# A hybrid attention and state space encoder block on 8 cores: the projection stage rebuilt

## Chip, cores and metric

The kernel runs on one Trainium2 chip with 8 NeuronCores, one program on all of them. There are 4 sequences of 4096 tokens; each pair of cores takes one, and each core of a pair produces 2048 of its tokens (the second core gets the sequence reversed). Nothing is exchanged between cores. The metric is the device time of the slowest core in microseconds. Engines are called PE (TensorE), DVE (VectorE), ACT (ScalarE), POOL (GpSimd) and SP (the queue that issues most DMAs).

## What is computed

```python
h = rms_norm(x, norm_mix_g)
proj = h @ w_in                      # 1024 -> q 512 | k 128 | v 128 | u 512
q = partial_rope(q, pos); k = partial_rope(k, pos)   # the first 16 of each head's 64 dims turn
attn = window_attention(q, k, v, sink)               # +-128 tokens
ys = s5_bidirectional(u, ...)        # 32 groups of 16 channels, 64 complex states each
ys = gelu(ys); ys = ys * sigmoid(ys @ w_glu)
mixed = concatenate([rms_norm(attn, ..), rms_norm(ys, ..)])
x = x + mixed @ w_out
up = depthwise_conv(rms_norm(x, norm_ffn_g) @ w_up)
x = x + (silu(gate) * val) @ w_down
return rms_norm(x, norm_final_g)
```

## The kernel before

Each engine has a program of its own (`tensor_program`, `vector_program`, `scalar_program`, `gpsimd_program`, `sync_program`), and every order is written out by hand. An engine counts its finished instructions in a semaphore of its own; `pe_at`, `dve_at`, `act_at` name the count at which a named step is done. An engine runs its instructions strictly in their written order, so whatever stands behind a waiting instruction waits too.

The stages follow one another: head (constants, parameters of the state space, weights), projections, state space scan, attention with the output projection, feed-forward up, feed-forward down.

**Head.** SP loads constants, four x tiles of group 0 (`xt`), then the eight 128 row blocks of w_in through two float staging buffers `wst`; ACT and DVE cast them to bf16 in turn (`w_in_bf`), and each load waits for the cast of the block two before. DVE works through a long chain of tiny operations on the state space parameters (`prm`, `PW`).

**Projections.** There are 8 groups of 512 tokens. For group g: ACT squares and sums each x tile, DVE makes the mean, ACT the root, DVE the reciprocal and `hb` = x times scale times `g_mix`. PE turns each 128 token tile of `hb` into a `psb` bank (there are two), and ACT (tiles 0 and 2) and DVE (tiles 1 and 3) copy them to `hT`. PE then multiplies: `u` in four chunks for all groups, `q` in four chunks, `k` and `v` for groups 0 to 4 only. Results lie in six PSUM banks (`psf`) which are taken in turn; PE waits for a bank until the engine that empties it is done. For each of the four q chunks and k, ACT copies to `qb`, PE multiplies `qb` with the rotation matrix `rmat`, and DVE forms `rta` = q cos, `rtb` = turned sin, and their sum. The tables `cosT` and `sinT` for 2304 positions are made before that in five blocks, each with one load of `pos`, eight DVE operations and two sines on ACT.

**Scan.** The 32 channel groups are worked in four chunks c, with two directions d. `to_states(c)` on DVE makes the input factors `Mc` (12 products and sums of 128x1024), `from_states(c)` the output factors `Wc` (also 12), `chunk_scan(c, d)` runs the recurrence. On PE, `turned_weights(c)` transposes `Mc`, `chunk_inputs(c, d)` multiplies the inputs `Ub` with it, `within(c)` forms the response inside a block of 16 tokens, `outputs(c)` the result, which ACT takes with the Gelu. On ACT, `table(c, d)` makes the sines that `chunk_scan(c, d)` needs. Attention starts when the last result is through.

Of the kernel before, what the change touches and what calls it, by code (L numbers as in the profile page):

```python
# [13 lines left out]
D = 1024  # L14
# [73 lines left out]
def build_once(known):  # L88
# [33 lines left out]
    qs_d = nc.dram_tensor("q_scr", [128, 4, T_QKV], BF16, kind="Internal").ap()  # L122
# [51 lines left out]
    gcol = fixed.alloc("gcol", [128, 4], F32)  # L174
# [3 lines left out]
    g_mix = Area(nc, 5.5, 9.5).alloc("g_mix", [128, D], F32)  # L178
# [45 lines left out]
    sc = Area(nc, 87.5, 196.25)  # L224
# [10 lines left out]
    mm = sc.pair("mm", [128, 4, 256], F32, 4)  # L235
# [70 lines left out]
    wst_in = [semaphore(f"wst_in{i}") for i in range(2)]  # L306
# [24 lines left out]
    def tensor_program(pe):  # L331
# [15 lines left out]
        def normed_group(g):  # L347
            for j in range(4):
                pb = b_bank("dve" if j % 2 else "act", "hT", g, j)
                place["tr", g, j] = pb  # L350
                pe.wait_ge(dve_done, dve_at("hb", g, j))
                for k in range(8):
                    ins = pe.transpose(pb[:, k * 128:(k + 1) * 128], hbs[j][:, k * 128:(k + 1) * 128], ident[:])  # L353
                ins.then_inc(pe_done, pe_up("tr", g, j))

        normed_group(0)
        pe.wait_ge(dve_done, dve_at("w_in", 7))
        pe.wait_ge(act_done, act_at("w_in", 6))
        for g in range(8):
            hT = hTs[g % 2]  # L360
            pe.wait_ge(act_done, act_at("hT", g, 2))
            pe.wait_ge(dve_done, dve_at("hT", g, 3))
# [6 lines left out]
            if g < NQKV_G:  # L369
                nn = qkv_tiles(g) * 128  # L370

                def turned(c):
                    pr = place["r", g, c] = f_bank("dve", "rtb", g, c)
                    pe.wait_ge(act_done, act_at("qb", g, c))
                    pe.matmul(pr[:, 0:nn], rmat[:], qb[c % 2][:, 0:nn], start=True, stop=True).then_inc(
                        pe_done, pe_up("r", g, c))

                for c in range(5):
                    pf = place["q", g, c] = f_bank("dve", "rta", g, c)
# [4 lines left out]
                    if c:  # L384
                        turned(c - 1)
                for j in range(qkv_tiles(g)):
# [5 lines left out]
                    if j == 0:  # L392
                        turned(4)
            if g < 7:
                normed_group(g + 1)
# [117 lines left out]
        chunk_inputs(0, 0)  # L513
        within(0)
        chunk_inputs(0, 1)
        for c in range(4):
# [4 lines left out]
            if c < 3:  # L521
                within(c + 1)
                chunk_inputs(c + 1, 1)
# [142 lines left out]
    def vector_program(v):  # L666
# [24 lines left out]

        v.wait_ge(act_done, act_at("dt"))
# [29 lines left out]
        tt(P(P_F16), P(P_T4), P(P_T5), SUB, "F16")  # L722
        v.wait_ge(act_done, act_at("half_sin"))
# [55 lines left out]
        def norm_scales(g):  # L779
            for j in range(4):  # L780
                s = stat4((4 * g + j) % 16)
                v.wait_ge(act_done, act_at("sq", g, j))
                ts(s[:, 1:2], s[:, 0:1], 1.0 / D, EPS, MUL, ADD, "ms", g, j)

        def norm_group(g):
            for j in range(4):
                s = stat4((4 * g + j) % 16)
                v.wait_ge(act_done, act_at("rms", g, j))
                v.reciprocal(out=s[:, 3:4], in_=s[:, 2:3]).then_inc(dve_done, dve_up("rstd", g, j))
            for j in range(4):  # L790
# [915 lines left out]
```

## Time and profile before

| | |
|---|---|
| time, median of 3 runs | 1227.68 us (1224.34 to 1229.02) |
| profiled execution, its own time | 1225.66 us |
| its span on the slowest core (core 6) | 1224.1 us, cores 1213.4 to 1224.1 us |
| busy, share of the span | PE 74%, DVE 67%, ACT 46%, POOL 16% |
| mean granted TensorE clock of the cores | 0.842 to 0.849 of full speed |

The span is what the trace covers; the execution's own time is 1.56 us more. The busy shares are averages over stages with different limits, so each stage is read by itself from the windows.

### The profile page before, as it was taken

The numbers are of one execution on the slowest core, as the hardware profiler recorded it, in microseconds if no ns is written. First come the engines' busy times: TensorE is split into PE (matmuls) and PEld (weight loads), VectorE is DVE, ScalarE is ACT, GpSimd is POOL, SyncE is SP. The second block draws the span as 40 slices with busy tenths as digits, with TensorE's granted clock in tenths as the row PEclk, the third lists the DMA queues.
The fourth block names the chain that finished last, engine by engine and source line by source line (L and its number), as shares of the span: only waits on it lengthen the run. The fifth ranks groups of instructions, "written<-read, shape, count | busy, mean of one in ns | idle before, by whom it ended". The sixth has DMA issues, their size and how long they took to land.

```text
span 1224.1 us, 18599 instructions; the slowest of 8 cores (1213.4 to 1224.1 us)
## 1 busy us (share of the span) xinstructions
PE 907.3 (74%) x5934; PEld 524.6 (43%) x5977; DVE 821.6 (67%) x1330; ACT 567.2 (46%) x991; POOL 195.0 (16%) x208
## 2 busy tenths in 40 slices
PE   0223888823485665686777767999999999799997
PEld 0112445413364554355333333555555555344443
DVE  4246677489999995042677765999999999423323
ACT  3214655553544531233576754666666666211111
POOL 0000001010000010200000002444444543200000
PEclk9976999865565655576898998999999999899999
DMA  5612344670060554501243425334333342223333
GB/s 146 205 27 73 122 137 136 189 121 1 10 125 29 81 101 143 153 1 52 70 138 104 135 90 70 52 52 61 52 53 52 53 61 36 69 69 104 103 126 115
DMA packets 70767, 107.68 MB, mean 88 GB/s; under 512 B 9904, under 2 KB 50096, under 8 KB 70672
## 3 DMA queue, kind: packets, MB, share of 16 engines
q1 hardware_dynamic: 40016, 75.15, 21.9%
q0 software_dynamic: 30656, 31.34, 13.9%
q8 instruction: 50, 0.82, 0.3%
q14 instruction: 45, 0.37, 0.1%
HBM read 95.84 MB, written 29.50 MB: 102 GB/s over the span
## 4 chain that ended last, share of the span: by engine, by line
PE 53%; DVE 20%; issue 11%; ACT 9%; DMA 6%; SPq 1%; DVEq 0%; ACTq 0%; POOL 0%; POOLq 0%
PE wide L650 22%; PE wide L662 12%; PE wide L504 4%; DVE mm L684 4%; DVE cv L690 3%; PE wide L366 3%; DVE mm L930 3%; PE wide L582 2%; ACT PT L1117 2%; PE wide L602 2%; DMA angb<-pos 2%; DVE x1t L690 2%; PE wide L381 2%; PE wide L572 1%; ACT h2b L1117 1%
## 5 line engine op out<-in xcount | busy, mean ns | idle before, releaser
L650 PE MATMUL wide<-h2T,wub 128*128 128x412 bf16 (+1 forms) x1760 | 310.2, 339 | 7.7 <-DMA wub<-w_up 7.7
L690 DVE SCALAR_TENSOR_TENSOR cv<-wide,cw,cv 128x410 f32<-128x410 f32 (+1 forms) x440 | 282.4, 645 | 38.9 <-ACT cv L1117 14.7
L650 PEld LDWEIGHTS wide<-h2T,wub 128*128 128x128 bf16 x1760 | 171.1, 97 | 146.6 <-issue 10.5
L1117 ACT ACTIVATE cv<-wide,cb,cw 128x410 f32<-128x410 f32 (+1 forms) x220 | 152.4, 693 | 117.2 <-PE wide L650 117.1
L1473 POOL TENSOR_TENSOR actT<-cv,cv 128x410 bf16<-128x410 f32 (+1 forms) x110 | 116.3, 1057 | 174.9 <-ACT cv L1117 155.7
L662 PE MATMUL wide<-wdn,actT 128*128 128x512 bf16 x564 | 132.0, 386 | 4.6 <-POOL actT L1473 4.1
L684 DVE TENSOR_TENSOR x<-wide,x1r 128x512 f32<-128x512 f32 x32 | 21.9, 691 | 109.3 <-DMA x1r<-x_scr 71.1
L662 PEld LDWEIGHTS wide<-wdn,actT 128*128 128x128 bf16 x576 | 57.1, 99 | 74.5 <-issue 8.7
L366 PE MATMUL wide<-hT,w_in_bf 128*128 128x512 bf16 x248 | 59.0, 398 | 10.6 <-DVE hT L800 9.0
L353 PE MATMUL psb<-ident,hb 128*128 128x128 bf16 x256 | 19.3, 230 | 60.2 <-DVE hb L690 31.8
L504 PE MATMUL wide<-Pr,Wc 64*128 64x136 bf16 x512 | 63.8, 316 | 0.0
L1117 ACT ACTIVATE stat<-stat 128x1 f32<-128x1 f32 x48 | 7.7, 196 | 115.0 <-DVE stat L687 114.5
L1117 ACT ACTIVATE cv<-cv 128x410 f32<-128x410 f32 (+1 forms) x110 | 58.5, 533 | 0.0
L504 PEld LDWEIGHTS wide<-Pr,Wc 64*128 64x128 bf16 x512 | 54.9, 143 | 6.7 <-issue 6.7
L684 DVE TENSOR_TENSOR PT<-PT,msk 128x1024 bf16<-128x1024 bf16 x33 | 22.5, 688 | 41.2 <-ACT PT L1117 41.2
L1117 ACT ACTIVATE PT<-wide 128x1024 bf16<-128x1024 f32 x50 | 49.1, 1020 | 2.4 <-PE wide L547 2.3
L1414 POOL TENSOR_TENSOR ang<-ang,angn 128x544 f32<-128x544 f32 (+1 forms) x8 | 17.7, 2218 | 200.4 <-ACT angn L1117 200.4
L494 PE MATMUL wide<-Ub,Tt 128*128 128x272 bf16 x32 | 12.9, 404 | 45.1 <-DVE Pr L690 42.2
L1117 ACT ACTIVATE Yg<-wide 128x272 f32<-128x272 f32 x32 | 12.9, 414 | 71.8 <-PE wide L504 71.8
L1117 ACT ACT_TABLE_LOAD x16 | 20.5, 1283 | 53.2 <-DVE stat L687 14.5
L482 PE MATMUL wide<-Ub,WB 128*64 128x136 bf16 (+1 forms) x256 | 21.8, 357 | 31.2 <-DVE mm L684 31.2
L381 PE MATMUL wide<-hT,w_in_bf 128*128 128x512 bf16 (+1 forms) x196 | 43.3, 367 | 0.4 <-DVE rta L684 0.2
(163 smaller groups left out, 1445.2 us busy)
## 6 DMA issues: line engine op xcount, KB each, us to landing
xt<-x SPq DMA_DIRECT2D x32, 512.0 KB, 6.2
wub<-w_up POOLq DMA_DIRECT2D x22, 512.0 KB, 8.7
xc<-x SPq DMA_DIRECT2D x17, 512.0 KB, 3.9
x_scr<-x1t POOLq DMA_DIRECT2D x17, 512.0 KB, 4.7
x1r<-x_scr SPq DMA_DIRECT2D x16, 512.0 KB, 4.1
y<-yo SPq DMA_DIRECT2D x16, 512.0 KB, 2.9
wst<-w_in SPq DMA_DIRECT2D x8, 640.0 KB, 5.9
wdn<-w_down POOLq DMA_DIRECT2D x18, 256.0 KB, 6.5
```

The source lines that it names most:

```text
L366: ins = pe.matmul(pf[:], w_in_bf[:, k, 768 + c * 128:896 + c * 128], hT[:, k, :], start=(k == 0), stop=(k == 7))
L381: ins = pe.matmul(pf[:, 0:nn], w_in_bf[:, k, c * 128:(c + 1) * 128], hT[:, k, 0:nn], start=(k == 0), stop=(k == 7))
L504: ins = pe.matmul(py[:, NC16 * sub:NC16 * sub + NC16], flat(W[rows, d, q, ri, 8 * sub:8 * sub + 8, :]), Pr[d][rows, 2 * ri + k, q, :], sta ...
L582: ins = pe.matmul(place["ssq"][:, 4 * t + b:4 * t + b + 1], sqs[:, k, b * 128:(b + 1) * 128], onec[:, 0:1], start=(k == 0), stop=(k == 3))
L602: ins = pe.matmul(pf[:], lhsT, wout_bf[:, k, hf * 512:(hf + 1) * 512], start=(k == 4), stop=(k == 3))
L650: ins = pe.matmul(pf[:, 0:n + 2], wub[(p // 2) % 2 * 2 + gv][:, k, p % 2 * 128:p % 2 * 128 + 128], h2T[:, k, 1 + t0:3 + t0 + n], start=(k ...
L662: ins = pe.matmul(pf[:], actT[:, p, n * 128:(n + 1) * 128], wdn[p][:, hf * 512:(hf + 1) * 512], start=(p == 0), stop=(p == NPAIR - 1))
L684: v.tensor_tensor(out=out, in0=a, in1=b, op=op).then_inc(dve_done, dve_up(*key))
L690: v.scalar_tensor_tensor(out=out, in0=a, scalar=s, in1=b, op0=op0, op1=op1).then_inc(dve_done, dve_up(*key))
L930: v.tensor_tensor_scan(out=mm[2 * ri + 1][:, q, 0:n], data0=rho, data1=mm[2 * ri][:, q, 0:n], initial=0.0, op0=MUL, op1=ADD).then_inc(dve_ ...
L1117: a.activation(out=out, in_=in_, func=func, **how).then_inc(act_done, act_up(*key))
L1473: g.tensor_tensor(out=actT[:, p, t * TW:t * TW + n], in0=cv[k % NC][0][:, 0:n], in1=cv[k % NC][1][:, 0:n], op=MUL).then_inc(pool_done, poo ...
```

## The change

Nine things, all before the attention stage:

1. The gain `g_mix` goes into w_in: both casts become multiplications by a column of `gcol` (one value per row of w_in), and `hb` is x times its scale alone. The mean is formed inside ACT's root (one instruction for four tiles).
2. Four `wst` buffers instead of two, and the even and odd `hT` copies of group 0 stand before the casts.
3. Columns of w_in are regrouped, so that the 16 turning dims of all 8 q heads are chunk 0, and those of both k heads the first 32 rows of k. Only these two tiles are rotated. ACT writes the other q chunks straight to `qst`. The later loads of q and k gather the heads again in 20 DMAs instead of 5.
4. One table of 512 positions is made in the head; the table of the next group is the last one turned by one fixed angle (four DVE operations).
5. PE starts a group with q chunk 0 and k, then u, then the rest; the transposes of the next group are spread between.
6. ACT squares group g+2 at the end of group g instead of g+1 at the start; DVE forms `hb` for g+1 at the start of group g.
7. `to_states` is cut in halves, and the 16 halves run in the 8 projection groups, two in each. Its inputs are loaded and made in the head.
8. `chunk_inputs(c, 1)` stands before `within(c)` on PE.
9. Scratch layout and buffer places follow.

```diff
+    wst = pj.pair("wst", [128, 1280], F32) + Area(nc, 180.25, 190.25).pair("wst_", [128, 1280], F32)
+        def turned_tile(g, j):
+            pb = b_bank("dve" if j % 2 else "act", "hT", g, j)
...
-        pe.wait_ge(dve_done, dve_at("w_in", 7))
-        pe.wait_ge(act_done, act_at("w_in", 6))
         for g in range(8):
...
+                for c in (0, 4):
+                    pf = place["q", g, c] = f_bank("dve", "rta", g, c)
...
             for c in range(4):
                 pf = place["u", g, c] = f_bank("act", "u", g, c)
...
+                if nn and c < 2:
+                    rotated(g, 4 * c)
+                if g < 7 and (c >= 2 or not nn):
+                    turned_tile(g + 1, c)
+            if nn:
+                for c in (1, 2, 3):
+                    pf = place["q", g, c] = f_bank("act", "q", g, c)
...
+                    if c < 3:
+                        turned_tile(g + 1, c - 1)
...
         turned_weights(0)
         chunk_inputs(0, 0)
+        chunk_inputs(0, 1)
         within(0)
-        chunk_inputs(0, 1)
...
             outputs(c)
             if c < 3:
+                chunk_inputs(c + 1, 1)
                 within(c + 1)
-                chunk_inputs(c + 1, 1)
...
+        def next_tables(g):
+            ts(ct[:], cs[:], step[:, 1:2], None, MUL, ALU.bypass, "ct", g)
+            ts(st[:], sn[:], step[:, 1:2], None, MUL, ALU.bypass, "st", g)
+            stt(ct[:], sn[:], step[:, 2:3], ct[:], MUL, ADD, "cosT", g + 1)
+            stt(st[:], cs[:], step[:, 0:1], st[:], MUL, ADD, "sinT", g + 1)
...
+        for g in range(8):
+            if g < 7:
+                norm_group(g + 1)
+            if g < NQKV_G:
+                rotated(g, 0)
+                rotated(g, 4)
+            to_states(g // 2, g % 2, 0)
+            if g < 7:
+                for j in (3, 1) if g < NQKV_G else (1, 3):
+                    odd_transposed(g + 1, j)
+            if g + 1 < NQKV_G:
+                next_tables(g)
+            to_states(g // 2, g % 2, 1)
...
-        to_states(0)
         from_states(0)
-        to_states(1)
         for c in range(4):
             chunk_scan(c, 0)
             chunk_scan(c, 1)
             if c < 3:
                 from_states(c + 1)
-            if c < 2:
-                to_states(c + 2)
...
         squares(0)
-        roots(0)
+        even_transposed(0, 0)
+        even_transposed(0, 2)
         for kc in (0, 2, 4, 6):
+            a.wait_ge(wst_in[kc % 4], 16 * (kc // 4 + 1))
+            act(w_in_bf[:, kc, :], wst[kc % 4][:], AF.Copy, "w_in", kc, scale=gcol[:, 4 + kc:5 + kc])
+        squares(1)
         for g in range(8):
-            if g < 7:
-                squares(g + 1)
-                roots(g + 1)
+            if g < NQKV_G:
+                stored(g, 0)
+                stored(g, 4)
...
+                stored(g, 1)
+                even_transposed(g + 1, 2)
+                stored(g, 2)
+                stored(g, 3)
+                even_transposed(g + 1, 0)
...
+            if g < 6:
+                squares(g + 2)
```

On PE, one whole projection group stands like this before. L353 is a transpose of one tile, L366 is u, L381 is q and k, L375 is a rotation, L389 is v.

```order
L366 MATMUL wide<-hT_86,w_in_bf 128x512 x32
L381 MATMUL wide<-hT_86,w_in_bf 128x512 x16
L375 MATMUL wide<-qb_89,rmat 128x512
L381 MATMUL wide<-hT_86,w_in_bf 128x512 x8
L375 MATMUL wide<-qb_90,rmat 128x512
L381 MATMUL wide<-hT_86,w_in_bf 128x512 x8
L375 MATMUL wide<-qb_89,rmat 128x512
L381 MATMUL wide<-hT_86,w_in_bf 128x512 x8
L375 MATMUL wide<-qb_90,rmat 128x512
```

The last k, its rotation, v and all four transposes of the next group follow it there. In the changed kernel the same group stands as below (L386 is q chunk 0 and k, L362 a rotation, L392 a u chunk, L403 a later q chunk, L411 v, L353 a transpose).

```order
L386 MATMUL wide<-hT_87,w_in_bf 128x512 x16
L392 MATMUL wide<-hT_87,w_in_bf 128x512 x8
L362 MATMUL wide<-qst_95,rmat 128x512
L392 MATMUL wide<-hT_87,w_in_bf 128x512 x8
L362 MATMUL wide<-kst_97,rmat 32x512
L392 MATMUL wide<-hT_87,w_in_bf 128x512 x8
L353 MATMUL psb<-ident,hb_84 128x128 x8
L392 MATMUL wide<-hT_87,w_in_bf 128x512 x8
L353 MATMUL psb<-ident,hb_85 128x128 x8
L403 MATMUL wide<-hT_87,w_in_bf 128x512 x8
L353 MATMUL psb<-ident,hb_82 128x128 x8
L403 MATMUL wide<-hT_87,w_in_bf 128x512 x8
```

The transposes now stand between products, in the order of tiles 2, 3, 0, 1, and tile 0's comes directly behind q chunk 1.

On ACT, this is the same group in the changed kernel: first the two tiles to be rotated, then u, then the later q chunks with the two `hT` copies between, v, and the squares of the group after next.

```order
L1128 ACTIVATE qst_95<-wide 128x512
L1128 ACTIVATE kst_97<-wide 128x512
L1128 ACTIVATE uJ<-wide 128x8x64 x4
L1128 ACTIVATE qst_95<-wide 128x512
L1128 ACTIVATE hT_86<-psb 128x8x128
L1128 ACTIVATE qst_95<-wide 128x512 x2
L1128 ACTIVATE hT_86<-psb 128x8x128
L1128 ACTIVATE vst_99<-wide 128x2x64 x4
L1128 ACTIVATE hb_82,nst<-xt_78 128x1024
```

The squares moved from ahead of a group's u copies to behind its v copies, where they stand ahead of the next group's first copy.

At the start of the scan, ACT's order is the same before and in the changed kernel; here it is in the changed one. `WB` are the transposed input factors, `Fb` and `Tt` belong to `within(0)`, and the four last rows are `table(0, 1)`.

```order
L1128 ACTIVATE WB_110<-psb 128x1024 x2
L1128 ACTIVATE WB_111<-psb 128x1024 x2
L1128 ACTIVATE Fb<-wide 128x8x16 x2
L1128 ACTIVATE Tt_112<-wide 128x4x128 x4
L1128 ACTIVATE Tt_112<-wide 128x4x8x16 x2
L1128 ACTIVATE sinC_118<-ang 128x1024
L1128 ACTIVATE cosC_116<-ang 128x1024
L1128 ACTIVATE cosC_116<-cosC_116 128x1024
L1128 ACTIVATE cosC_116<-cosC_116,onec 128x1024
```

Nothing moved in these rows; what moved is on PE, where `within(0)` now stands behind `chunk_inputs(0, 1)`.

## Rows read from the trace of the kernel before

**Rows 1.** Windows of core 6: stretch, its length, busy per engine, clock, DMA.
```profile
0.00:57.20 57.20, 4.04 (x32) 3.12 (x33) 22.77 (x83) 16.85 (x26) 1.21 (x6) 1.00 0.61 171
69.30:108.00 38.70, 0.04 (x1) 0.07 (x1) 18.21 (x43) 12.70 (x27) 0.00 (x0) 0.56 0.10 24
123.96:247.40 123.44, 104.30 (x698) 57.34 (x706) 77.80 (x144) 69.65 (x146) 7.11 (x12) 0.97 0.44 141
171.55:195.26 23.71, 20.56 (x139) 11.22 (x141) 16.93 (x29) 12.95 (x28) 1.78 (x3) 1.00 0.40 124
247.40:327.57 80.17, 22.23 (x272) 19.28 (x273) 78.21 (x86) 36.16 (x57) 9.62 (x4) 0.55 0.30 47
327.57:382.15 54.58, 35.49 (x360) 29.27 (x361) 53.95 (x61) 26.67 (x43) 4.06 (x2) 0.56 0.36 75
436.75:458.00 21.25, 20.28 (x164) 16.22 (x164) 20.19 (x27) 8.11 (x13) 0.77 (x1) 0.50 0.53 113
436.75:482.79 46.04, 31.59 (x296) 25.43 (x297) 36.81 (x48) 12.49 (x21) 0.77 (x1) 0.54 0.58 148
```

**Rows 2.** Head: timeline of ACT and DVE, then the page's DMA row of `wst`.
```profile
16.04 1.06 ACT L1117 ACTIVATE hb<-xt 128x1024 bf16<-128x1024 f32 x1 [1.00 <-DMA xt<-x]
20.86 1.06 ACT L1117 ACTIVATE hb<-xt 128x1024 bf16<-128x1024 f32 x1 [0.16 <-DMA xt<-x]
27.24 0.76 DVE L684 TENSOR_TENSOR PW<-hT 128x256 f32<-128x256 f32 x2
...
wst<-w_in SPq DMA_DIRECT2D x8, 640.0 KB, 5.9
```

**Rows 3.** Projection groups: timeline, start and length in us, engine, tiles, idle before.
```profile
175.85 4.87 DVE L690 SCALAR_TENSOR_TENSOR hb<-xt,stat,g_mix 128x1024 bf16<-128x1024 f32 x4
191.60 1.02 ACT L1117 ACTIVATE hT<-psb 128x1024 bf16<-128x1024 bf16 x1 [0.22 <-PE psb L353]
195.26 6.85 PE L366 MATMUL wide<-hT,w_in_bf 128*128 128x512 bf16 x31 [1.33 <-DVE hT L800]
...
225.93 9.37 PE L366 MATMUL wide<-hT,w_in_bf 128*128 128x512 bf16 x31 [1.50 <-DVE stat L687]
```

**Rows 4.** DVE operations of the shapes that the change uses: timeline.
```profile
73.44 0.69 DVE L690 SCALAR_TENSOR_TENSOR angb<-sinT,angb 128x512 f32<-128x512 f32 x1
263.53 6.78 DVE L684 TENSOR_TENSOR mm<-PW,bbar 128x1024 f32<-128x1024 f32 x4
272.68 4.63 DVE L684 TENSOR_TENSOR mm<-ncraw,PW 128x1024 f32<-128x1024 f32 x4
277.23 2.35 DVE L684 TENSOR_TENSOR Wc<-mm,mm 128x1024 bf16<-128x1024 f32 x2
528.00 2.74 DVE L687 TENSOR_SCALAR wout_bf<-wst_ssm,gcol 128x1024 bf16<-128x1024 f32 x4
```

**Rows 5.** Scan: timeline of ACT and PE, then the landing times of `Ub`.
```profile
291.14 1.05 ACT L1117 ACTIVATE sinC<-ang 128x1024 f32<-128x1024 f32 x1
294.38 1.15 ACT L1117 ACTIVATE cosC<-cosC,onec 128x1024 f32<-128x1024 f32 x1
304.61 3.63 PE L482 MATMUL wide<-Ub,WB 128*64 128x256 bf16 x32 [14.06 <-DVE mm L684]
327.57 0.38 PE L494 MATMUL wide<-Ub,Tt 128*128 128x272 bf16 x1 [9.76 <-DVE Pr L690]
403.31 0.42 ACT L1117 ACTIVATE Yg<-wide 128x272 f32<-128x272 f32 x1 [2.07 <-PE wide L504]
411.82 0.60 ACT L1117 ACTIVATE Tt<-wide 128x512 bf16<-128x512 f32 x1 [0.26 <-PE wide L467]
416.56 1.94 ACT L1117 ACTIVATE WB<-psb 128x1024 bf16<-128x1024 bf16 x2 [1.46 <-PE psb L419]
512.88 1.04 PE L547 MATMUL wide<-qT,kT 64*128 64x512 bf16 x4 [10.10 <-DMA vaug<-v_scr]
...
DMA to landing us min/median/max: 3.3/6.9/11.4
```

More of the change, by code:

```diff
@@ L357, in tensor_program, with rotated @@
-        pe.wait_ge(dve_done, dve_at("w_in", 7))
-        pe.wait_ge(act_done, act_at("w_in", 6))
+        def turned_tile(g, j):
+            pb = b_bank("dve" if j % 2 else "act", "hT", g, j)
+            place["tr", g, j] = pb
+            pe.wait_ge(dve_done, dve_at("hb", g, j))
+            for k in range(8):
+                ins = pe.transpose(pb[:, k * 128:(k + 1) * 128], hbs[j][:, k * 128:(k + 1) * 128], ident[:])
+            ins.then_inc(pe_done, pe_up("tr", g, j))
+        def rotated(g, c):
+            nn = qkv_tiles(g) * 128
+            rows = 128 if c == 0 else 32
+            src = qst[g % 2][:, 0, 0:nn] if c == 0 else kst[g % 2][:, 0:nn]
+            pr = place["r", g, c] = f_bank("dve", "rtb", g, c)
+            pe.wait_ge(act_done, act_at("q", g, c))
+            pe.matmul(pr[0:rows, 0:nn], rmat[:, 0:rows], src, start=True, stop=True).then_inc(pe_done, pe_up("r", g, c))
@@ L368, in tensor_program @@
                 ins.then_inc(pe_done, pe_up("u", g, c))
[L369 to L379, printed above, removed]
+                if nn and c < 2:
+                    rotated(g, 4 * c)
+                if g < 7 and (c >= 2 or not nn):
+                    turned_tile(g + 1, c)
+            if nn:
+                for c in (1, 2, 3):
+                    pf = place["q", g, c] = f_bank("act", "q", g, c)
                     for k in range(8):
@@ new lines, in rotated @@
+        def rotated(g, c):
+            n, rows = qkv_tiles(g) * 128, slice(0, 128 if c == 0 else 32)
+            out = qst[g % 2][rows, 0, 0:n] if c == 0 else kst[g % 2][rows, 0:n]
+            v.wait_ge(act_done, act_at("q", g, c))
+            if c == 0:
+                after("sinT", g)
+                if g:
+                    after("rot", g - 1, 4)
+            else:
+                after("rot", g, 0)
+            tt(rta[rows, 0:n], place["q", g, c][rows, 0:n], cosT[g % 2][rows, 0:n], MUL, "rta", g, c)
+            v.wait_ge(pe_done, pe_at("r", g, c))
+            tt(rtb[rows, 0:n], place["r", g, c][rows, 0:n], sinT[g % 2][rows, 0:n], MUL, "rtb", g, c)
+            after("rtb", g, c)
+            tt(out, rta[rows, 0:n], rtb[rows, 0:n], ADD, "rot", g, c)
@@ new lines, in vector_program, with v3 @@
+        norm_group(0)
+        odd_transposed(0, 1)
+        odd_transposed(0, 3)
+        for kc in (1, 3, 5, 7):
+            v.wait_ge(wst_in[kc % 4], 16 * (kc // 4 + 1))
+            ts(w_in_bf[:, kc, :], wst[kc % 4][:], gcol[:, 4 + kc:5 + kc], None, MUL, ALU.bypass, "w_in", kc)
+        v.wait_ge(b_in, 64)
+        v.wait_ge(act_done, act_at("w_in", 6))
+        after("w_in", 7)
+        ts(ncraw[:], ncraw[:], -1.0, None, MUL, ALU.bypass, "ncraw")
+        def v3(ap):
+            return ap.rearrange("p (a c) -> p a c", c=16)
```

343 lines of the change are left out of this document (142 added, 201 removed).

## The prediction

> **What bounds the kernel now.** I read the table of windows first [rows 1]. In the head PE does 4.04 us of work in 57.20. From 69.30 to 108.00 PE is busy 0.04 us: ACT makes sine tables ahead of the copies that PE's first rotation needs. The eight groups from 123.96 to 247.40 then run at about 23.71 each while v and q are made, with PE busy 20.56 of it; the rest is the hand-over of `hT` at the end of a group. From 247.40 to the first `outputs` at 327.57 DVE is busy 78.21 of 80.17: DVE alone sets that end. In the next window (54.58) it is busy 53.95. Only in the last chunk (46.04) has DVE room, 9 us, and there it waits for `chunk_inputs(3, 1)`, which stands behind `within(3)`. So a product removed counts where DVE fills the window, and a copy moved on ACT counts where PE waits for it. The rest, from 482.79 on, is not touched.
>
> **The sum is made against the profiled execution** (1225.66 us); the median of the runs is 2.02 more, added at the end.
>
> **Head and group 0.** DVE's parameter chain ends at 27.24 + 0.76 = 28.0 [rows 2]. The table operations now stand in it: one product of 0.69, and some five shorter ones, together about 2.3, so 30.3. `hb` is now a tensor_scalar: four of its shape took 2.74 against 4.87 for the four with the gain [rows 3, 4]. hb is done at 33.3, the copies of `hT`, now ahead of the casts, at about 36. The casts then find four blocks in place, and the next four are issued between 36.5 and 38. Four x tiles landed at (20.86 - 16.04) / 3 = 1.6 us apart, 512 KB each [rows 2], so a 640 KB block takes 2.0 us once the stream flows: about 8 us behind a first latency of 4 to 6 (5.9 median), the last block at 47 to 50. Behind these, SP has queued 1 MB for the input factors and then 2 MB of x group 1: another 10 us, until 58. ACT squares x group 1 before it may copy q chunk 0, so PE gets through q, k and one u and then stands until 59. The bb products (about 6 us) fit before that on DVE if their loads are not last; if they are, 1 us more. From the squares' end a group needs 18.4 more (next part), and about 1.5 for a clock that fell while PE stood. Group 1 starts at 79 instead of 123.96: **minus 45**. Bounds: 75 if the loads stream without loss, 84 if the eight blocks and x share the engines badly.
>
> **Groups 1 to 7.** PE's work falls by three rotations to about 19.9. But the group has a new chain. Take PE's first product as zero. ACT finishes the v copies at 0.8, squares four tiles (1.06 each [rows 2]) and roots: 5.15. Only then does DVE start `hb` (0.25 + 2.75): 8.15, then rta of q chunk 0, which takes a PSUM bank that u chunk 2 waits for: u chunk 2 starts at 9.2 where PE alone would be there at 7.3. Two u chunks (6.85 / 4 = 1.7 each [rows 3]) with two transposes, then q chunk 1 end at 15.3. Directly behind stands the transpose of tile 0, whose bank is emptied by ACT's copy of tile 2, which is written behind ACT's copy of q chunk 1: 0.6 + 1.02 [rows 3] and three hand-overs, so PE goes on at 17.25. Two q chunks, two transposes and v (1.85): 23.5. DVE has 17.8 us in this: hb 3.0, two rotations 4.1, two halves of `to_states` 7.2 (2 x 3 operations of 4.63 / 4 and 2.35 / 2 [rows 4]), two copies 1.4, turned tables 2.2; it isn't the bound. I take 23.6 for a full group, 20.8 for group 4 (2304 positions are 4.5 groups, so it has 256 tokens of q, k and v), and for groups 5 to 7, where the first transpose waits for a late `hb` (5.9 where u chunk 0 ends at 1.7), 14.2 + 13.3 + 6.85, and 3 for the clock: after idle stretches of this kind a run of u took 9.37 instead of 6.85 [rows 3]. Sum 70.8 + 20.8 + 37.2 = 128.8 against 123.44: **plus 5.4**. Bounds: minus 8 if PE's own work (19.9) were the limit, plus 12 if every estimate of a hand-over is half short.
>
> **To the first outputs.** Zero is now the end of the projections. DVE still has 3.5 us of `to_states`, then fills and skips 2.6, then `from_states(0)`: 2 x (4.63 + 2.35) = 14.0 [rows 4], plus 2.15 where POOL subtracts at the same time (the same four products took 6.78 instead of 4.63 then [rows 4]). `chunk_scan(0, 0)` starts at 22.3; `Ub` has landed by then. But now a new wait: `chunk_inputs(0, 1)` needs the first four products of that scan (25.0), takes 3.63 [rows 5] to 28.7, and `within(0)` stands behind it. `within` takes 403.0 to 411.7, 8.7 us [rows 5]: 37.4. ACT's `table(0, 1)` is written behind ACT's copies of `within(0)`, 38.0, and takes 291.14 to 295.5, 4.4 us [rows 5]: 42.4. DVE, done with `chunk_scan(0, 0)` at 31.5, waits 11 us for it. Then `chunk_scan(0, 1)`, 16.3: the first `outputs` at 59.0 instead of 80.17: **minus 21.2**. Bounds: minus 32 if DVE weren't held, minus 17 if the inputs `Ub` are late by 4.
>
> **The four chunks.** DVE's 14 us of `to_states` leave two periods of 54.6. DVE's loop would be 54.6 - 14.0 = 40.6. PE's is now the longer: outputs 21.25 [rows 1], `chunk_inputs(c+1, 1)` 3.3, `within(c+1)` 8.7, then ACT has 3.4 of turns (free at 416.56 - 1.46 = 415.1, where `within` ended at 411.7) and 1.94 of copies [rows 5] before the second weights can be turned (0.9), `chunk_inputs(c+2, 0)` 2.0: 41.3. Two of 41.3 instead of 54.6: minus 26.6. In the last period nothing is turned for a next chunk and no POOL product disturbs: `chunk_inputs(3, 1)` ends at 24.5, directly behind the outputs, and the next outputs stand at 38.3 instead of 46.04: minus 7.7. Together **minus 34.3**. Bounds: minus 29 and minus 38.
>
> **Attention onwards** costs nothing as long as q and k arrive. They may be loaded about 7 us before the last outputs start, and PE's first score came 512.88 - 482.79 = 30.1 after it, held by v [rows 5]: 37 us of cover. `Ub` comes in 16 loads of 16 partitions, landing 3.3 to 11.4 us after issue [rows 5], side by side. 20 such loads need SP for about 10 us. Nothing.
>
> **Sum:** -45 + 5.4 - 21.2 - 34.3 = -95.1. 1225.66 - 95.1 = 1130.6, plus 2.0 is 1132.6: **1132 us**.
>
> **The rivals.**
> *PE sets the pace of the groups.* For it: DVE and ACT are idle a third of the time. Against it: the chain above is written into ACT's order. Five full or half groups 3.5 shorter and tails 1 or 2 shorter: 1116 us.
> *The new waits are dearer.* If the squares' loads come 5 later in the head, each group runs at 25 and the wait for `table(0, 1)` grows with a late `Ub`: 5 + 7 + 4, 1148 us. For it: five engines are coupled in each group, and every hand-over was taken at its shortest.
> *TensorE's clock falls in the groups.* The row for it is the 9.37 at 225.93; against it the clock 1.00 at 20.56 busy of 23.71 [rows 1, 3]. If all matmuls of all groups ran at half speed: 5 groups 17 to 20 longer, 3 groups 8 longer, 1132 + 115 = 1247 us; it decides only if nearly all do. At a third of them, 1170.
> The Trainium skill, TensorE: Matmul & The Clock Gate, in the part on the clock gate, says that "the default state is throttled, and activity releases the throttle". By that rule the idle pieces that the change puts inside a group speak for this rival; the trace agrees as far as the 9.37.
> *q and k arrive late* (the slower side). Were the 20 loads served one after another at 6.9 each [rows 5], they would need 138, 101 more than the cover, and the first score would wait: 1132 + 101 = 1233 us. It decides from 5 us a load (100 to serve, 1195), and is slower than now from 6.7. Against it: the 16 loads of `Ub` overlapped.
> The Trainium skill, DMA: Bandwidth & Descriptors, in its rules for kernel authors, puts the most bandwidth at 128 partitions and 1 MiB or more in a DMA, which speaks against loads of 16 and 48 rows; by it this rival gains, and no row here has such loads with rows of 4 KB.
> *DVE's head chain grows instead*: the tables stand in front of the weights; but PE would have been idle there anyway, 2 us, within the first term's bounds.
>
> **How the numbers follow.** The forecast 0.55, PE's pace 0.13, dearer waits 0.22, the clock 0.05 (mostly at 1170), q and k late 0.03, no effect 0.02. The range goes from just below PE's pace to just beyond the dearer waits, 1112 to 1152; the cases outside it and the tails hold 2 in 10. Within 0.5% is about what a measurement of this kernel can't tell from no change. Faster 0.96, same 0.01, slower 0.03.
>
> **What would show it.** Right: group 1's first product near 79, a PE wait of about 2 us behind each q chunk 1 and a DVE wait of about 11 us before `chunk_scan(0, 1)` on ACT's cosC, periods of 41, 41 and 38 between outputs. Wrong: a group length of 20 or of 26, a clock below 0.9 in groups 1 to 4, a first score that waits for `qT`, or loads of w_in that land much later than 50.

## The result, and the profile after

The changed kernel takes 1156.63 us (median of 5 runs) against 1229.02 of before (the 3 runs shown ahead and 2 more): ratio 0.9417, 95% interval 0.939 to 0.9444. Two of its five executions, 1245.13 and 1275.47 us, had one die disturbed and are left out of the ratio. The direction was right, the size not: 1132 was forecast and 1112 to 1152 given as the range. The profiled execution took 1155.75 us, with a span of 1154.2 on core 0.

The windows of core 0 after, in the form of [rows 1] (stretch, length, busy per engine, clock, DMA):

```profile
80.37:209.49 129.12, 103.87 (x683) 56.18 (x694) 94.45 (x120) 65.77 (x128) 9.28 (x15) 0.96 0.42 130
103.51:127.36 23.85, 20.23 (x137) 10.71 (x141) 17.84 (x24) 12.21 (x27) 1.82 (x3) 1.00 0.41 123
209.49:269.08 59.59, 21.82 (x272) 18.82 (x273) 48.11 (x59) 36.31 (x57) 7.74 (x4) 0.58 0.41 62
269.08:290.01 20.93, 19.96 (x152) 15.95 (x152) 20.11 (x26) 8.01 (x12) 0.00 (x0) 0.50 0.30 70
290.01:341.02 51.01, 35.18 (x361) 28.89 (x360) 40.16 (x48) 26.52 (x42) 6.12 (x2) 0.57 0.45 81
341.02:392.02 51.00, 35.57 (x361) 29.30 (x360) 40.15 (x48) 26.50 (x42) 6.98 (x4) 0.53 0.60 96
392.02:409.58 17.56, 11.85 (x145) 9.76 (x145) 16.69 (x22) 4.49 (x9) 0.00 (x0) 0.50 0.60 115
440.14:1154.20 714.06, 631.33 (x3625) 334.36 (x3656) 462.67 (x781) 354.39 (x612) 161.85 (x176) 0.93 0.34 76
```

Three of the four booked terms stand within 1.5 us. Group 1 starts at 80.37 (79 forecast). Groups 1 to 7 take 129.12 (128.8). From the projections' end to the first `outputs` it is 59.59 (59.0). The fourth doesn't. `outputs(0)` starts at 269.08 and `outputs(3)` at 409.58: 140.5 us in three periods, where before had 155.2 (482.79 - 327.57) and the forecast 120.9. That is 19.6 us of the 25.1 that are missing in the profiled time (1155.75 against 1130.6).

In the two inner periods no engine is full: PE 35, DVE 40, ACT 27 of 51 us. DVE's own work would have allowed 41. PE's rows say who is late (start, length, idle before and its releaser):

```profile
310.03 0.41 PE L512 MATMUL wide<-Ub,Tt 128*128 128x272 bf16 x1
326.09 0.39 PE L512 MATMUL wide<-Ub,Tt 128*128 128x272 bf16 x1 [12.57 <-ACT Yg L1128]
377.10 0.38 PE L512 MATMUL wide<-Ub,Tt 128*128 128x272 bf16 x1 [12.15 <-ACT Yg L1128]
409.58 0.39 PE L512 MATMUL wide<-Ub,Tt 128*128 128x272 bf16 x1 [5.16 <-DVE Pr L708]
```

`outputs(1)` started at 310.03, 40.95 us after `outputs(0)`: the 41.3 of the prediction. But it wrote two results into the two PSUM banks that `outputs` takes in turn, and the third waited 12.57 us until ACT had taken the first with the Gelu (`Yg`). What ACT did meanwhile, from the last copy of `within(1)` on:

```profile
301.88 0.60 ACT L1128 ACTIVATE Tt<-wide 128x512 bf16<-128x512 f32 x1 [0.26 <-PE wide L485]
302.38 1.29 ACT L1128 ACTIVATE ang<-sidx,prm 128x136 f32<-128x136 f32 x4
...
305.07 1.92 ACT L1128 ACTIVATE WB<-psb 128x1024 bf16<-128x1024 bf16 x2
308.39 1.28 ACT L1128 ACT_TABLE_LOAD   x1 [1.40 <-POOL ang L1430]
...
312.38 1.69 ACT L1128 ACTIVATE ang<-sidx,prm 128x256 f32<-128x256 f32 x4
...
316.27 1.92 ACT L1128 ACTIVATE WB<-psb 128x1024 bf16<-128x1024 bf16 x2
319.83 1.06 ACT L1128 ACTIVATE sinC<-ang 128x1024 f32<-128x1024 f32 x1 [1.63 <-POOL ang L1430]
...
324.24 1.28 ACT L1128 ACT_TABLE_LOAD   x1
325.53 0.71 ACT L1128 ACTIVATE Yg<-wide 128x272 f32<-128x272 f32 x2
```

From 302.48 to 325.53 ACT makes both sine tables of chunk 2 and copies that chunk's transposed input factors (`WB`), with two waits for POOL (1.40 and 1.63) between: 23.05 us, and all of it is written ahead of the first Gelu of chunk 1. From one end of `outputs` to the next the loop is then: `chunk_inputs(c+1, 1)` and `within(c+1)` with its copies 12.5 (290.01 to 302.48), ACT's stretch 23.05, the first Gelu and the six results that wait for it 15.5 (325.53 to 341.02): 51.0. ACT is busy for half of it only, so its share of busy time says nothing of this.

### The profile page after: what moved, and what is told of

It is laid out like the page before. It is cut to its first block, busy times and chain, and to the rows that moved or that the text cites. A ratio compares the mean times of both kernels' runs of the same rounds, so it can differ in the third digit from the quotient of the medians.

```text
span 1154.2 us, 18255 instructions; the slowest of 8 cores (1146.2 to 1154.2 us)
## 1 busy us (share of the span) xinstructions
PE 910.4 (79%) x5916; PEld 524.2 (45%) x5962; DVE 764.7 (66%) x1214; ACT 555.2 (48%) x957; POOL 196.3 (17%) x208
## 4 chain that ended last, share of the span: by engine, by line
PE 62%; ACT 13%; DVE 9%; issue 7%; DMA 5%; SPq 1%; POOL 1%; ACTq 0%; DVEq 0%; POOLq 0%
PE wide L668 25%; PE wide L680 13%; PE wide L522 4%; PE wide L392 4%; PE wide L600 2%; ACT PT L1128 2%; PE wide L620 2%; PE wide L403 2%; DVE x1t L708 2%; ACT hb L1128 2%; PE wide L590 2%; DVE cv L708 1%; PE psb L353 1%; ACT h2b L1128 1%; DMA xt<-x 1%
## 5 line engine op out<-in xcount | busy, mean ns | idle before, releaser
L392 PE MATMUL wide<-hT,w_in_bf 128*128 128x512 bf16 x248 | 64.3, 404 | 7.8 <-DVE rta L702 3.6
L522 PE MATMUL wide<-Pr,Wc 64*128 64x136 bf16 x512 | 60.9, 306 | 0.0
L353 PE MATMUL psb<-ident,hb 128*128 128x128 bf16 x256 | 22.0, 238 | 48.7 <-DVE hb L705 39.1
L1128 ACT ACTIVATE stat<-stat 128x1 f32<-128x1 f32 x16 | 3.2, 203 | 114.2 <-DVE stat L705 114.2
L522 PEld LDWEIGHTS wide<-Pr,Wc 64*128 64x128 bf16 x512 | 52.4, 138 | 6.5 <-issue 6.3
L702 DVE TENSOR_TENSOR mm<-ncraw,PW 128x1024 f32<-128x1024 f32 x32 | 45.2, 1472 | 0.8
L353 PEld LDWEIGHTS psb<-ident,hb 128*128 128x128 bf16 x256 | 18.7, 107 | 57.0 <-issue 52.5
L392 PEld LDWEIGHTS wide<-hT,w_in_bf 128*128 128x128 bf16 x256 | 25.2, 103 | 37.8 <-issue 16.3
L1459 POOL DMA_DIRECT2D x_scr<-x1t x17 | 9.1, 534 | 194.2 <-DVE rden L702 99.9
```

The source lines that it names most:

```text
L392: ins = pe.matmul(pf[:], w_in_bf[:, k, 768 + c * 128:896 + c * 128], hT[:, k, :], start=(k == 0), stop=(k == 7))
L522: ins = pe.matmul(py[:, NC16 * sub:NC16 * sub + NC16], flat(W[rows, d, q, ri, 8 * sub:8 * sub + 8, :]), Pr[d][rows, 2 * ri + k, q, :], sta ...
L702: v.tensor_tensor(out=out, in0=a, in1=b, op=op).then_inc(dve_done, dve_up(*key))
L1128: a.activation(out=out, in_=in_, func=func, **how).then_inc(act_done, act_up(*key))
```

## The experiments

Theory A: this stretch of ACT sets the two inner periods. Rival B: PE or DVE do, and the wait would only change its name. P and Q are theories on the smaller waits. The rate of each kernel is its ratio to the kernel before, run beside it; differences from the changed kernel are (ratio - 0.9417) x 1227 us. With both intervals they are uncertain by 4 to 7 us, so a difference under 5 needs the trace beside it. Lengths inside one trace are the sharper measure, starting times are not: in the nine traces whose kernels are the same up to there, group 1 starts between 79.87 and 81.93, and the last block of w_in reaches PE between 49.6 and 52.1. Where a starting time is compared below, it is counted from group 1's start too. Of the nine parts of the change only 7 and 8 are undone by themselves; what each of the others is worth alone is not measured.

**Turns among the Gelus.** ACT's order alone:

```
                 table(c + 1, 0)
-                turns(c + 1, 1)
                 to_states(c + 1, 1)
-                table(c + 1, 1)
             for g in range(8):
                 ... Gelu ...
+                if c < 3: turns_piece(c + 1, 1, g)   # one of its six operations
             if c < 3:
+                table(c + 1, 1)
                 within(c + 1)
```

> Theory A: in the chunk periods PE waits 12 us for a PSUM bank, because ACT takes the first result of outputs(c) with the Gelu only behind both tables of the next chunk. Here the turns of table(c+1, 1) stand between the Gelus and table(c+1, 1) behind them; nothing else moves. A: the waits of 12.57 and 12.15 shrink to about 1, the ends of outputs(0), (1), (2) come 42 us apart instead of 51, outputs(3) starts 17 us earlier, 1139.5 us. Rival B (ACT isn't the limit, DVE's or PE's own work is): the wait only moves to DVE, which now gets table(c+1, 1) late, and the period stays at 49 to 51, 1153 to 1157 us.

Measured: 1137.59 us, 0.9282 (0.9262 to 0.9301), 16.6 us less. Its windows from one end of `outputs` to the next, and PE's waits:

```profile
287.74:329.78 42.04, 36.68 (x362) 30.07 (x362) 40.56 (x50) 26.12 (x42) 4.19 (x2) 0.54 0.52 98
329.78:370.65 40.87, 35.27 (x361) 29.18 (x360) 39.03 (x48) 26.06 (x42) 4.15 (x2) 0.63 0.42 81
```
```profile
309.86 0.38 PE L512 MATMUL wide<-Ub,Tt 128*128 128x272 bf16 x1 [2.00 <-DVE Pr L708]
351.90 0.28 PE L512 MATMUL wide<-Ub,Tt 128*128 128x272 bf16 x1 [1.68 <-DVE Pr L708]
```

The waits for `Yg` are gone, the periods are 42.0 and 40.9, and DVE is now busy 40.56 of 42.04. That is close to the 40.6 that the prediction gave for DVE's loop, and to its 41.3 for a period, reached only when ACT's order allows it. A holds; B would have kept 49 to 51.

**First table.** `table(0, 1)` ahead of `within(0)` on ACT, one line moved:

```
         to_states(0, 1)
+        table(0, 1)
         within(0)
-        table(0, 1)
```

> Only table(0, 1) stands ahead of the copies of within(0) on ACT. A: DVE's wait of 10.66 us before chunk_scan(0, 1) is gone and outputs(0) starts 10.5 earlier, but its third result must wait for the Gelu behind table(1, 1), which comes only 5.8 earlier, so PE waits 5 us there and the time falls by 5.8 us, to 1151. Rival B (a wait removed counts in full): minus 10.5, 1146 us.

Measured: 1148.91 us, 0.9368 (0.9347 to 0.9389), 6.0 less.

```profile
259.46 0.38 PE L512 MATMUL wide<-Ub,Tt 128*128 128x272 bf16 x1 [1.87 <-DVE Pr L708]
270.17 0.38 PE L512 MATMUL wide<-Ub,Tt 128*128 128x272 bf16 x1 [5.69 <-ACT Yg L1128]
```

`outputs(0)` starts 9.62 earlier (11.2, counted from group 1's start), and its third result then waits 5.69 for ACT instead of 0.97; `outputs(3)` starts 5.1 (6.6) earlier. A wait of 10.66 us taken away gave 6, because at the next wait ACT was only 5 us behind. B's 10.5 would be 0.933, just outside what the intervals allow.

**Within first.** The change's part 8 undone on PE: `within(c)` again ahead of `chunk_inputs(c, 1)`.

> PE's order undone: within(c) ahead of chunk_inputs(c, 1) again. A: the chain within, copies, turns, tables, Gelu starts 3.6 us earlier in each period, so the periods fall to 47 (minus 8 in two), outputs(0) comes 3.6 earlier, and only the last period pays, 7.4 more: minus 4, 1152 us. Rival B (the order is worth what the prediction booked for it): periods of 50 instead of 41 would have been its loss; with the waits as measured at least 5 us more in each of three periods, 1170 us or more.

Measured: 1150.09 us, 0.9378 (0.9356 to 0.94), 4.8 less. B (1170) falls. The ends of `outputs` are 48.3 and 48.3 apart instead of 51.0, and the last period is 7.4 longer. From the transposes behind the projections to `outputs(0)` it is 51.9 us instead of 58.4, as DVE's wait for the table falls from 10.66 to 4.17. Together 4.5 less: so this part of the change cost time in the kernel as it stands, because it puts `within` later and ACT's stretch stands behind `within`. The two ratio intervals overlap, so it is the trace that shows this. A's minus 4 was partly luck: it had 3.6 instead of 6.5 in the first place and 4 a period instead of 2.7, and the two errors cancel.

```profile
310.54 0.39 PE L512 MATMUL wide<-Ub,Tt 128*128 128x272 bf16 x1 [7.51 <-DVE Pr L708]
318.79 0.39 PE L512 MATMUL wide<-Ub,Tt 128*128 128x272 bf16 x1 [3.22 <-ACT Yg L1128]
```

**States in the scan.** The halves of `to_states` of chunks 1 to 3 are made in the scan again, as before the change: those of chunk 1 behind `from_states(0)`, those of c+2 behind `from_states(c + 1)`.

> The input factors of chunks 1 to 3 are made in the scan again, 14 us of DVE each, those of chunk 0 stay in groups 0 and 1. A: 14.5 us in full before outputs(0); in the two periods DVE's 54.2 takes the place of the 51.0 that ACT sets, 3.2 each: plus 21, 1177 us, with the PE wait for the Gelu near zero. Rival B (DVE's products count in full everywhere, as the prediction booked them): plus 42, 1198 us. Group lengths stay within 0.3 us of 23.3 by both.

Measured: 1184.63 us, 0.9664 (0.9643 to 0.9685), 30.3 more: between A's 21 and B's 42. The 14.5 ahead of `outputs(0)` are there (it starts at 284.44 against 269.08; 13.9 later, counted from group 1's start). The periods became 60.6 and 55.8, where A had said 54.2. The window is the first of them; behind it come PE's wait and the three starts of DVE's `from_states`:

```profile
302.89:363.52 60.63, 36.90 (x361) 30.54 (x360) 59.17 (x65) 26.63 (x42) 4.89 (x2) 0.53 0.37 68
```
```profile
316.14 3.62 PE L500 MATMUL wide<-Ub,WB 128*64 128x256 bf16 x32 [10.69 <-DVE mm L702]
```
```profile
284.18 4.63 DVE L702 TENSOR_TENSOR mm<-ncraw,PW 128x1024 f32<-128x1024 f32 x4
337.84 4.63 DVE L702 TENSOR_TENSOR mm<-ncraw,PW 128x1024 f32<-128x1024 f32 x4
393.64 4.63 DVE L702 TENSOR_TENSOR mm<-ncraw,PW 128x1024 f32<-128x1024 f32 x4
```

DVE's part of A held: DVE runs without a gap from 267.89 on, and its loop takes 53.66 and 55.80 us (in the second a pair of `Wc` sums takes 4.50 instead of 2.35, beside a subtraction on POOL). What A left out is where ACT's stretch begins. `chunk_inputs(1, 1)` waits 10.69 for DVE's first products of `chunk_scan(1, 0)`, which now stand behind the factors; `within(1)` is behind it on PE, and ACT's 23 us behind that. So the waits for the Gelu were not near zero but 7.96 and 9.15, and the first period is 51.0 + 10.7 = 61.7 against 60.6 measured. In the second both accounts give about what was measured, 51.0 + 5.85 = 56.9 and DVE's own 55.8, and this run doesn't tell them apart.

**ACT longer.** The same rounding is repeated in ACT's stretch:

```
             after("turns_a", c, d, 3)
+            if c and d:
+                for x in range(4):
+                    act(angn[:, :, 0:n], ang[:, :, 0:n], AF.Copy, "again", c, x)
+                    after("again", c, x)
             act(angn[:, :, 0:n], ang[:, :, 0:n], AF.Copy, "turns_i", c, d)
```

> The order stays as in the changed kernel; ACT only rounds the angles of the second table of chunks 1 to 3 five times instead of once, the same numbers each time: 4 more operations of about 1.1 us in the stretch between within and the first Gelu, and no work for any other engine. A (this stretch of ACT sets the period): 4.5 us in each of three places, plus 13.5 over the changed kernel. Rival B (ACT has room, DVE or PE sets it): the wait only changes its name, plus 0 to 2 us.

Measured: 1166.21 us, 0.9511 (0.949 to 0.9533), 11.5 more than the changed kernel. The three waits for the Gelu grow by 4.7 (from 0.97), 3.9 and 5.1:

```profile
278.25 0.38 PE L512 MATMUL wide<-Ub,Tt 128*128 128x272 bf16 x1 [5.69 <-ACT Yg L1128]
333.80 0.39 PE L512 MATMUL wide<-Ub,Tt 128*128 128x272 bf16 x1 [16.46 <-ACT Yg L1128]
389.35 0.38 PE L512 MATMUL wide<-Ub,Tt 128*128 128x272 bf16 x1 [17.23 <-ACT Yg L1128]
```

That is 13.7, A's 13.5. `outputs(0)` gives 2 us of it back: one subtraction on POOL no longer falls beside DVE's `Pr` product ahead of it, which takes 0.69 instead of 2.80. Work added to an engine that is busy half of the time came back nearly one for one. With the first kernel this shows A from both sides.

**Tile 2 copied early.** ACT's copy of transposed tile 2 ahead of those of u chunk 3 and q chunk 1.

```
                 act(uJ[...], place["u", g, c], ...)
-                if g >= NQKV_G and g < 7 and c in (0, 2):
+                if g < 7 and (c == 2 or (g >= NQKV_G and c == 0)):
                     even_transposed(g + 1, c)
             if g < NQKV_G:
                 stored(g, 1)
-                even_transposed(g + 1, 2)
```

> Only ACT's order in groups 0 to 4: the copy of transposed tile 2 stands ahead of the copies of u chunk 3 and q chunk 1. The prediction's theory P (the wait of 1.86 us behind q chunk 1 is the bank that ACT has not emptied, and nothing else is late by less): four waits of 1.86 and one of 1.65 go, 9 us less than the changed kernel, a full group 21.6. Rival Q (the chain of five engines has little slack elsewhere): another wait of over 1 us appears in each group, and 0 to 3 us are won.

Measured: 1142.51 us, 0.9312 (0.9282 to 0.9343), 12.9 less. After (first fence) and this kernel (second), the start of a group, and the place of the wait in the changed kernel:

```profile
80.37 3.40 PE L386 MATMUL wide<-hT,w_in_bf 128*128 128x512 bf16 x15 [0.39 <-ACT vst L1128]
97.03 0.61 PE L353 MATMUL psb<-ident,hb 128*128 128x128 bf16 x8 [1.86 <-ACT hT L1128]
103.51 3.61 PE L386 MATMUL wide<-hT,w_in_bf 128*128 128x512 bf16 x15 [0.18 <-ACT vst L1128]
```
```profile
78.82 3.61 PE L386 MATMUL wide<-hT,w_in_bf 128*128 128x512 bf16 x16 [0.18 <-ACT vst L1128]
100.15 3.61 PE L386 MATMUL wide<-hT,w_in_bf 128*128 128x512 bf16 x16 [0.18 <-ACT vst L1128]
```

The first group falls from 23.14 to 21.33, and `outputs(0)` starts at 260.07, 9.0 earlier, of which 7.5 lie behind group 1's start, where four of the five waits were: P's 9. No new wait appeared. The other 4 of the 12.9 are within the comparison's uncertainty (5 us here).

**Late transposes**, in groups 5 to 7: four transposes behind u chunks 2 and 3, instead of one behind each chunk.

> Groups 5 to 7, which the prediction gave 34.4 plus 3 for the clock: the four transposes of the next group stand behind u chunks 2 and 3 instead of one behind each chunk. P: the waits for hb of 3.98 and 3.13 us go, and two operands stay at full clock behind them, against 0.5 more at each group's end: 10 us less than the changed kernel. Q: hb isn't ready then either, as the squares behind it start with the group before, and 3 to 5 us are won.

Measured: 1151.12 us, 0.9376 (0.9342 to 0.941), 5.0 less, with an uncertainty as large; in its trace the projections end 0.9 earlier and `outputs(0)` starts 2.1 earlier (2.1 and 3.3, counted from group 1's start). The wait of 3.98 for `hb` fell to 0.53 and the other went, but DVE then had a half of `to_states` in hand when the transposed tiles came (its copy ends 3.04 us late for PE). P's 10 falls, and Q's 3 to 5 fits, though not for Q's reason. **Groups 5 to 7** puts DVE's halves behind those copies as well:

> The late transposes of the run before, and DVE's order in groups 5 and 6 changed with them: the copies of the transposed tiles no longer stand behind a half of the input factors. There the late transposes alone won 1 us in the trace, as PE waited 3.04 us for a DVE copy instead. P (these groups wait for whatever hT copy is last): the projections end 7 us earlier than in the changed kernel and the time falls by 6 to 7. Q (DVE's factors only move and hold the scan instead): minus 1 to 2.

Measured: 1154.23 us, 0.9395 (0.9369 to 0.9421), 2.7 less, which the interval doesn't tell from no change. The projections end 3.2 earlier (207.43 against 210.64 for the transposes behind them; 4.5, counted from group 1's start), with waits for `hb` of 1.65 and 2.94 left in them. But the scan doesn't start earlier:

```profile
236.78 3.62 PE L503 MATMUL wide<-Ub,WB 128*64 128x256 bf16 x32 [9.26 <-DVE mm L705]
270.93 0.38 PE L515 MATMUL wide<-Ub,Tt 128*128 128x272 bf16 x1 [9.16 <-DVE Pr L711]
```

`outputs(0)` starts 1.9 later than in the changed kernel (0.5, counted from group 1's start). DVE's factors had only moved, and DVE is what the scan waits for: Q.

**Head, copies first.** ACT copies q chunk 0 and k of group 0 ahead of the squares of group 1, and DVE rotates them ahead of `hb`.

> Head: ACT copies q chunk 0 and k before it squares x group 1, DVE rotates them before it makes hb of group 1. P (group 1 waits for this chain, PE stood 4.39 us for q chunk 0): PE goes on at 55 instead of 61, the first transposed tile is limited by hb at 62.9 instead of coming at 67.3, group 1 starts 4.4 us earlier: minus 4.4. Q (the loads of x group 1, which end at 58.8, set group 1's start alone): minus 0 to 1.

Measured: 1151.62 us, 0.9389 (0.9342 to 0.9436), which the interval doesn't tell from no change; in the trace group 1 starts at 78.52. The last block of w_in came at 51.69 there; in the six traces of the same head where it came as late (51.8 to 52.1), group 1 starts at 81.2 to 81.9. So 2.7 to 3.4 were won: nearer to P's 4.4 than to Q's 0 to 1. PE no longer waits for q chunk 0, but 3.40 for `hb`, since DVE's rotations (to 63.2) now stand ahead of it.

**Two angle sets**, the full form of the first experiment. A second set of angle buffers takes the place of `bbar` and `braw`, which are done by then, and two gain loads are moved from c == 1 to c == 3 for it.

```
         to_states(0, 1)
+        table(0, 1)
+        turns(1, 0)
+        turns(1, 1)
         within(0)
-        table(0, 1)
         for c in range(4):
             if c < 3:
-                turns(c + 1, 0)
                 to_states(c + 1, 0)
                 table(c + 1, 0)
-                turns(c + 1, 1)
                 to_states(c + 1, 1)
                 table(c + 1, 1)
             for g in range(8):
                 ... Gelu ...
+                for piece in later[2 * g:2 * g + 2]:   # of turns(c + 2, 0) and (c + 2, 1)
+                    turns_piece(*piece)
```

> The scan's ACT program: two sets of angles, so that the turns of both tables of chunk c+2 stand between the Gelus of chunk c; both tables of a chunk directly behind the copies of its factors; table(0, 1) ahead of within(0). A (ACT's 23 us between within and the first Gelu set the period): outputs(0) 10.5 us earlier with a wait of 1 for the Gelu instead of 5.7, periods 41.5 instead of 51, the last 17.6: 29 us less than the changed kernel. Rival B (the periods then go by DVE, which gets nothing earlier): no more than the 16 of the turns among the Gelus and the 6 of the first table, 22.

Measured: 1126.59 us, 0.918 (0.9146 to 0.9214), 29.1 less, A's figure.

```profile
258.73 0.38 PE L512 MATMUL wide<-Ub,Tt 128*128 128x272 bf16 x1 [6.50 <-DVE Pr L708]
264.73 0.38 PE L512 MATMUL wide<-Ub,Tt 128*128 128x272 bf16 x1 [0.97 <-ACT Yg L1128]
307.02 0.38 PE L512 MATMUL wide<-Ub,Tt 128*128 128x272 bf16 x1 [3.48 <-ACT Yg L1128]
342.83 2.03 PE L500 MATMUL wide<-Ub,WB 128*64 128x136 bf16 x32 [5.42 <-DMA Ub<-u_scr]
```

The periods are 42.3 and 42.8. In the second a new wait shows: `chunk_inputs(3, 0)` needs the inputs of chunk 3, whose buffer comes free only behind `outputs(1)`, and PE stands 5.42 us for the load. Whether that costs as much is for the last two kernels.

**Together.** All of these, with `load_u(c + 2)` ahead of the last three loads of results:

> All together: two angle sets, tile 2 copied early, the head's copies first, groups 5 to 7 as in the last run, and the loads of Ub for chunk c+2 ahead of the last three loads of results (with two angle sets chunk_inputs(3, 0) waited 5.42 us for them). If the waits are apart in time and each kernel's gain holds: minus 29, 10, 2, 7 and 5 from the changed kernel's 0.9417 of before, 1154 on this chip: 1101 us. Rival: they share slack, the second wait at each place is as late, and half of the small ones' 24 is lost: 1113 us.

Measured: 1114.32 us, 0.909 (0.9073 to 0.9108). It beats both kernels, 40 us under the changed one and 9.1% under the one before, but its time is the rival's 1113, not 1101.

```profile
246.35 0.39 PE L515 MATMUL wide<-Ub,Tt 128*128 128x272 bf16 x1 [5.86 <-DVE Pr L711]
287.38 0.39 PE L515 MATMUL wide<-Ub,Tt 128*128 128x272 bf16 x1 [3.92 <-DVE Pr L711]
```

> The last combination without its changes to groups 5 to 7 and without the earlier loads of Ub: two angle sets, tile 2 copied early and the head's copies first. The combination measured 0.909 of before. If the two parts left out gave their booked 7 and 5 us there, and the loss against 1101 lies in the other three, this kernel is 12 us slower, 0.919. If they gave nothing, because DVE's input factors end no earlier and chunk_inputs(3, 0) then waits for DVE instead of Ub, it is 0.909 to 0.911 again, 0 to 2 us off, with outputs(0) starting within 1 us of the combination's 246.35.

Measured: 1115.77 us, 0.9104 (0.908 to 0.9129), 0.0014 or 1.7 us from the combination, with an uncertainty of 4.

```profile
332.41 2.02 PE L500 MATMUL wide<-Ub,WB 128*64 128x136 bf16 x32 [5.79 <-DVE mm L702]
```

So the changes to groups 5 to 7 and the earlier load gave little of their booked 12 (2.6 in the traces, from group 1's start to `outputs(3)`). `outputs(0)` comes 2.2 later here (248.53; I had allowed 1). `chunk_inputs(3, 0)` waits 5.79 for DVE's products, with the load no longer in question; the 5.42 for the load had DVE right behind it. The two larger of the three parts that are left add up: from group 1's start to `outputs(3)` the two angle sets alone took 26.8 off, tile 2 alone 7.6, both together here 35.0. So the rival had the number of the combination but not its reason: it was not half of each small gain that was lost, but two of the four that gave almost nothing, as DVE is what the scan waits for next.

## Why the prediction missed

*Head and group 0: right.* 80.37 for 79, with 2 us between executions. PE stood from 56.6 to 60.99 for q chunk 0, behind ACT's squares of group 1, as written (to 59). The last block of w_in reached PE at 50.1.

*Groups 1 to 7: right, and by the chain described.* 129.12 for 128.8; full groups 23.1 to 23.9 for 23.6, group 4 20.15 for 20.8, groups 5 to 7 38.7 for 37.2, so that part of the agreement is errors that cancel. The wait behind q chunk 1 is 1.86 for the 2 forecast, and taking it away gave the 9 us that five of them make.

*The first outputs: right.* 59.59 for 59.0, with DVE's wait of 10.66 for 11. What I had not seen is that only 6 of these 11 us could be won back (first table).

*The four chunks: wrong, and this is the miss.* The failed step is the sum for PE's loop, "`chunk_inputs(c+2, 0)` 2.0: 41.3", on which the term of minus 34.3 rests; measured, the term is minus 14.7 (140.5 for 155.2). Each row in it was right (added up they give 41.5, a slip of 0.2), and `outputs(1)` did start 41.0 after `outputs(0)`. I ended the chain at the start of `outputs` and took its length (21.25) for fixed, though only two of its eight results find an empty bank. ACT's chain I followed as far as the second weights, not through the tables to the Gelu that empties the banks. The price stood in the trace of before, in ACT's rows between [rows 5]'s 411.82 and the first Gelu:

```profile
420.18 1.28 ACT L1117 ACT_TABLE_LOAD   x1 [1.67 <-DVE Pr L690]
...
436.48 1.06 ACT L1117 ACTIVATE sinC<-ang 128x1024 f32<-128x1024 f32 x1 [6.49 <-DVE Pr L690]
...
442.19 0.71 ACT L1117 ACTIVATE Yg<-wide 128x272 f32<-128x272 f32 x2
```

442.19 - 412.42 = 29.8, less the 8.2 of waits for DVE, is 21.6. Ahead of it stand `chunk_inputs(c+1, 1)`, `within(c+1)` and its last copy (3.3, 8.7 and 0.6), behind it the Gelus and six results (442.19 to 458.00, 15.8): a loop of 50. DVE's 54.6 covered it with 5 us to spare, and in the order of before, where `within` stands first, with 8. When the change took 14 us from DVE, 4.6 a period could come back, not 13.3. Booked so, the term is minus 16.9 (155.2 less two periods of 50 and one of 38.3), and the forecast 1150. Measured, the two periods are 51.0 from end to end of `outputs`, 12.57 and 12.15 of each PE's wait for the Gelu.

*The last period: right behind its `outputs`.* From the end of `outputs(2)` to `outputs(3)` it is 17.56, where 38.3 - 21.25 = 17.1 was booked. From start to start the three periods are 41.0, 51.6 and 47.9 for the forecast 41, 41 and 38, as the second and the third hold a wait for the Gelu inside `outputs`.

*Attention onwards: nearly.* The first score came 30.56 after `outputs(3)` began (30.1 before), and waited for v, not for q or k: the rival of late q and k is out. The rest took 714.06 us on this core, 711.2 on core 6 before. Over all eight cores it is 706.8 to 714.1 with a median of 710.7, and was 706.7 to 711.2 with a median of 708.6: some 2 us more, hardly clear of the spread, and no run isolates them.

*The other rivals.* PE's pace (1116) fell: the groups keep 23 us until the copy is moved. The clock in groups 1 to 7 was 0.96, and 1.00 in a full one, as [rows 1] had it. "The new waits are dearer" named the right time, but not the place: none of the three waits that it listed grew.

## What to carry to other kernels

When an engine's work is cut, look for the next loop, not the next busy share: write down for each stage what empties its buffers, and follow the emptying engine's written order from its last release to that instruction. A stage with two banks ends when they are emptied, not some fixed time after it starts. Where one engine's stretch begins behind another's instruction, a delay of that instruction adds to it, even if each loop alone is shorter than the period (the 60.6 of the kernel with the states in the scan). And a wait taken away gives only the distance to the second-latest releaser.

## What the runs showed of the hardware

POOL's subtraction and DVE's products slow each other. The first fence is POOL, the second DVE, both of the changed kernel:

```profile
255.13 1.34 POOL L1430 TENSOR_TENSOR ang<-ang,angn 128x544 f32<-128x544 f32 x1 [29.19 <-ACT angn L1128]
305.31 2.95 POOL L1430 TENSOR_TENSOR ang<-ang,angn 128x544 f32<-128x544 f32 x1 [39.07 <-ACT angn L1128]
```
```profile
275.83 4.63 DVE L702 TENSOR_TENSOR mm<-ncraw,PW 128x1024 f32<-128x1024 f32 x4
307.17 5.58 DVE L702 TENSOR_TENSOR mm<-ncraw,PW 128x1024 f32<-128x1024 f32 x4
315.12 6.78 DVE L702 TENSOR_TENSOR mm<-ncraw,PW 128x1024 f32<-128x1024 f32 x4
```

The subtraction takes 1.34 us or 2.95, the four products 4.63, 5.58 or 6.78. In the turns-among-the-Gelus kernel, where the same two subtractions of a period fall elsewhere, POOL is busy 4.19 a period instead of 6.12. DVE's products that read PSUM (`wide`) aren't slowed: 1.21 us at 255.94, beside the subtraction of 1.34. The Trainium skill, SBUF — State Buffer, in its section on the two separate sides, describes an exclusive lock between a DVE operation with two SBUF inputs and one of GpSimd; the rows agree so far as each engine takes longer beside the other, POOL by 1.6 us, DVE by 0.95 and 2.15, and as products with one input in PSUM keep their time.

`outputs` keeps PE busy 19.96 of 20.93 us at a granted clock of 0.50, the lower level, as it did before (20.28 of 21.25 in [rows 1]). A full group of projections, busy 20.23 of 23.85, had 1.00.
